# Down weights of the expert pairs issued by ScalarE instead of SyncE

**Trace summary.** The page is one execution under the profiler, slowest core; times in us unless marked ns, Lnnn a source line. Parts: engine busy times, 40 slices in busy tenths (PEclk is TensorE's granted clock), DMA queues, the critical chain, the costliest instruction groups (busy, mean ns, idle before and its releaser), DMA issues. The chain is left out here.

```text
span 3226.4 us, 36702 instructions
## 1 busy us (share of the span) xinstructions
PE 2939.0 (91%) x14204; PEld 2201.3 (68%) x14204; DVE 1852.1 (57%) x2542; ACT 1160.4 (36%) x1707; POOL 361.4 (11%) x398
## 2 busy tenths in 40 slices
PE   7998777999999898887786699999999999999998
PEld 7887764666778586332232687788888888888887
DVE  4124856886753685111111753756784778787878
ACT  3442335665343441100001422135542363434344
POOL 0001013211100000111111200001110011111110
PEclk8998989999999999999998799999999999999999
DMA  3111100001631138999997422146766555566663
GB/s 101 44 51 14 11 15 1 1 1 48 162 124 56 41 72 346 420 420 420 420 420 323 174 66 55 66 143 164 177 144 202 150 118 118 124 128 127 124 131 91
DMA packets 183069, 468.67 MB, mean 145 GB/s; under 512 B 48432, under 2 KB 62384, under 8 KB 155376
## 3 DMA queue, kind: packets, MB, share of 16 engines
q1 hardware_dynamic: 134176, 367.94, 31.2%
q0 software_dynamic: 47584, 94.40, 15.4%
q10 hardware_dynamic: 1152, 4.19, 0.3%
HBM read 438.68 MB, written 45.41 MB: 150 GB/s over the span
## 5 line engine op out<-in xcount | busy, mean ns | idle before, releaser
L2217 PE MATMUL mlp_ps<-mlp_w_ring,mlp_a_ring 128*128 128x512 f32 x1680 | 382.8, 389 | 1.9 <-PEq L580 1.9
L2217 PEld LDWEIGHTS mlp_ps<-mlp_w_ring,mlp_a_ring 128*128 128x128 f32 x1680 | 315.0, 188 | 67.4 <-issue 2.3
L2217 PE MATMUL mlp_ps<-mlp_a_ring,mlp_w_ring 128*128 128x512 f32 x1344 | 306.4, 389 | 1.3 <-ACT mlp_normed L4791 1.3
L2217 PEld LDWEIGHTS mlp_ps<-mlp_a_ring,mlp_w_ring 128*128 128x128 f32 x1344 | 252.0, 188 | 53.6 <-issue 1.5
L3516 PE MATMUL ffn_ps<-moe_wgu,moe_rowsT 128*64 128x512 f32 x1024 | 240.2, 624 | 42.8 <-DMA moe_wgu<-in_moe_w_up_dram 20.8
L2107 ACT ACTIVATE mlp_w_ring<-mlp_raw 128x1024 fp32r<-128x1024 f32 x126 | 133.6, 1060 | 346.6 <-PE mlp_ps L2217 325.9
L3552 DVE TENSOR_TENSOR moe_hid<-ffn_ps,moe_gated 128x256 f32<-128x256 f32 x32 | 13.6, 424 | 402.7 <-ACT moe_gated L3564 402.7
L2217 PE MATMUL gates_ps<-gates_a_ring,gates_w_ring 128*128 128x512 f32 x1008 | 229.0, 389 | 0.4 <-issue 0.4
L2121 DVE TENSOR_TENSOR mlp_w_ring<-mlp_raw,mlp_w_ring 128x1024 fp32r<-128x1024 f32 x126 | 154.0, 1222 | 113.9 <-ACT mlp_w_ring L2107 113.3
L2217 PEld LDWEIGHTS gates_ps<-gates_a_ring,gates_w_ring 128*128 128x128 f32 x1008 | 189.1, 188 | 39.9 <-issue 0.8
L3516 PEld LDWEIGHTS ffn_ps<-moe_wgu,moe_rowsT 128*64 128x64 f32 x1024 | 78.3, 143 | 184.2 <-issue 159.0
(11 more groups left out here) (611 smaller groups left out, 5898.8 us busy)
## 6 DMA issues: line engine op xcount, KB each, us to landing
moe_wgu<-in_moe_w_gate_dram SPq DMA_DIRECT2D x64, 1024.0 KB, 27.8
moe_wgu<-in_moe_w_up_dram SPq DMA_DIRECT2D x64, 1024.0 KB, 28.6
moe_wd<-in_moe_w_down_dram SPq DMA_DIRECT2D x64, 1024.0 KB, 28.0
mlp_raw<-in_w_ff_dram POOLq DMA_DIRECT2D x80, 512.0 KB, 6.2
mlp_raw<-in_w_ff_dram SPq DMA_DIRECT2D x64, 512.0 KB, 3.7
m_w_raw<-in_w_in_dram SPq DMA_DIRECT2D x48, 256.0 KB, 2.8
mix_w_raw<-in_w_in_dram SPq DMA_DIRECT2D x40, 256.0 KB, 2.6
gates_raw<-in_w_in_dram POOLq DMA_DIRECT2D x20, 512.0 KB, 8.3
```

Source lines behind the costliest of these rows:

```text
L2217: ins = self.nc.tensor.matmul(self.ps[:, 4 * banks + tile], l, r, start=(opens and h == k == n == 0), stop=(h == k == 1 and n == 2), skip_ ...
```

**Starting point.**

| what | before |
|---|---|
| median of 3 runs (lowest to highest) | 3229.61 us (3224.57 to 3229.8) |
| profiled execution: its own time, its span | 3228.18 us, 3226.4 us |
| TensorE matmuls busy, share of the span | 2939.0 us, 91% |
| VectorE, ScalarE, GpSimd busy | 1852.1, 1160.4, 361.4 us |
| HBM read, written | 438.68 MB, 45.41 MB |
| first and last start of a matmul of the up product | 1265.5 us, 1752.1 us |
| down weight loads: number, size, median time from issue to landing | 64, 1024 KB, 28.0 us |

**Computes.**

```python
def expert_block(args):
    xb, e = args
    hb = jax.nn.silu(xb @ w_gate[e]) * (xb @ w_up[e])   # w_gate, w_up: 1024 x 256, float32
    return hb @ w_down[e]                               # w_down: 256 x 1024
...
out = lax.map(expert_block, (rows.reshape(n_blocks, MOE_BLOCK, D), block_e)).reshape(-1, D)
contrib = out[dest] * w_sorted[:, None].astype(out.dtype)
```

**Patch.** SyncE no longer issues down weights for pairs 3 to 31. ScalarE issues those of pair n + 3 in program order behind its evacuation of block n. For pairs 0 to 2, and in the blocks for overflow, all is as it was.

```diff
@@ load_expert_weights
     for h in range(parts):
         for i in range(2):
             load_half(sp, a, weights, w, parts, expert, h, i)
-    before[1]()
-    load_down(sp, a, weights, w, parts, expert)
+    if before[1]:
+        before[1]()
+        load_down(sp, a, weights, w, parts, expert)
@@ ExpertBlocks.sync
         def body(n, b, use):
             if not isinstance(n, int) or n >= 3:
-                self.steps.load_weights(sp, n, b, n * 2)
+                st = self.steps
+                load_expert_weights(sp, st.a, (st.wgu, st.wd, st.gu_in, st.d_in), b, 2, n * 2,
+                                    (lambda: wait_for(sp, st.up_done, n - 2), None))
@@ ExpertBlocks.scalar
         def body(n, b, use):
             st.gate(act, n, b)
             st.take_result(act, n, b, use)
+            if nxt := ahead(n, b, use, 3):
+                load_down(act, st.a, (st.wgu, st.wd, st.gu_in, st.d_in), nxt[1], 2, nxt[0] * 2)
```

**Estimate beforehand.** The prediction took the DMA engines to bound the expert stage. It added 4.9 us for a later last up product to 3229.6 us and subtracted 0, giving 3234.5 us; it predicted 3234 us, range 3223 to 3243 us.

**After the run.** The kernel needs nearly the same time, 0.17% more.

| | before | after |
|---|---|---|
| median of 15 runs each | 3227.72 us | 3232.36 us |
| lowest to highest | 3221.52 to 3230.11 us | 3225.95 to 3237.67 us |
| ratio, 95% interval | | 1.0017 [1.0010, 1.0025] |
| profiled execution, its time and span | 3228.18 us, 3226.4 us | 3237.64 us, 3235.9 us |

What follows compares the result with a forecast made beforehand.

Steps and rivals of the forecast that it cites:

- the DMA engines are the limit: Expert stage, 1280 to 1720 us: every DMA engine is busy throughout, together moving 418 to 420 GB/s; no issuing engine limits.
- two queues carry no more bytes than one: Expert stage loads: the change removes no bytes, engines stay full, and the last byte still lands about 1750.5 us.
- ScalarE has room for the issues: Expert stage: ScalarE can take 2 of 6 issues per pair, as it idles 10.78 us before pair 30's gate.
- the down weights overtake: Last pair's loads: down weights on their own queue pass its gate and up weights, so up weights land last.
- The step that was off: Last pair's up product waits for the last up weights, starting near 1750.5 us instead of 1745.61 us.
- the 4.9 us: End of the expert stage: the later start of the last pair's up product, added whole to the kernel's time.
- the total would move by 0.15%: Whole kernel: 3229.6 + 4.9 - 0 = 3234.5 us, 0.15% more.
- A slowdown of over 0.2%: Whole kernel: the outcome slower by over 0.2%, chance 0.33.
- The sum: Whole kernel: 3229.6 us plus 4.9 us minus 0 gives 3234.5 us.
- The other side: Expert stage: two queues feed engines better, 1% of 440 us being 4.4 us; 3225 us; faster by over 0.2%, chance 0.17.

Runs made afterwards that it cites:

- the issuers exchanged: The kernel after the change, but from pair 3 ScalarE issues gate and up weights and SyncE down weights; 3230.67 us against 3227.06 us before, ratio 1.0011 [1.0000, 1.0023].

**Why the prediction was right, and where its sum was off.**

The main cause: the expert stage is bound for most of its length by loads at 418 to 421 GB/s before and after, and moving the down weights to a queue of their own changed only which bytes come first. The down weights, for which nothing had waited, land 12.3 us after their issue instead of 28.0 us, the up weights 33.2 us instead of 28.6 us. When the loads run out, the up product of the last pair but one starts 10.0 us late, and the stage ends 6.8 us late in the trace; the whole program took 5.5 us more (ratio 1.0017 [1.0010, 1.0025]). With the down weights of the last four pairs alone put back behind their gate and up weights, the stage took 493.04 us, against 492.90 us before the change and 499.70 us after it; with the last two pairs alone moved, it took 501.06 us (some 1.7 us of it a lower granted clock) and the kernel 1.0024 [1.0011, 1.0037] of the time before.

- That the DMA engines are the limit and two queues carry no more bytes than one held: 193.07 MB between 1280 and 1740 us before and 193.12 MB after, 420 GB/s in both. The Trainium skill says the same under "DMA: Bandwidth & Descriptors", section "Issuing engines are not separate DMA queues": all issuers' transfers run on the same 16 engines, and a second issuer saves only issuing time. The trace agrees: SyncE's median issue of up weights fell from 2.12 us to 0.43 us, and the kernel became no faster by it.
- That ScalarE has room for the issues held: the two issues of a pair take 0.82 us, inside the 7.01 us that ScalarE idles ahead of the next pair's gate, and its evacuations still start about 0.05 us behind the down product. With the issuers exchanged the stage was 6.05 us longer than before, so it does not matter which engine issues.
- That the down weights overtake held: they land 12.3 us after their issue, against 28 to 33 us on the queue with the gate and up weights, and 12.7 us when SyncE's queue was the one that held them alone. The same page of the Trainium skill, section "Queues, rings and completion order", states that each engine takes turns between the queues that have work. The landing times agree with it.
- The step that was off is the size, and the pair that sets it. The prediction let the last pair's up product wait for the last byte, near 1750.5 us, and took the 4.9 us from there. In the trace the transfers end just before 1752 us, the last up load is recorded as landed at 1752.7 us, and the last up product starts at 1754.59 us without any wait for it. What comes late is the pair before (pair 30; the last is 31): its gate and up weights, the last of which landed at 1742.0 us, have both last pairs' down weights ahead of them, four loads of 1024 KB, 4.19 MB, which at 420 GB/s are 10.0 us, and its up product is 10.0 us late by the trace. Then TensorE runs two blocks without a stop: its last two up products start 12.5 us apart (1742.07 and 1754.59 us), where before they were 15.7 us apart (1729.88 and 1745.61 us) as the loads still set the pace. So 10.0 - 3.2 = 6.8 us reach the end. The forecast let the last pair's down weights pass only that pair's own gate and up weights; they also pass those of the pair before. No backlog from earlier pairs is needed for that: with only the last two pairs' down weights moved, pair 30's up product was 9.7 us late as well.
- That the total would move by 0.15% came out as 0.17%. The fine agreement is partly luck, as the trace's term is 6.8 us and not 4.9 us, and the measured 5.5 us have an interval of 3.2 to 8.1 us. A slowdown of over 0.2%, to which a chance of 0.33 was given, is not excluded by it. The sum also began from 3229.6 us, the median of three runs, where 15 runs give 3227.72 us.
- The other side, two queues that feed the engines 1% better, did not occur: no stretch in the middle of the stage shows a higher rate than before.

**What to carry to other kernels.**

Where one queue already kept the DMA engines full, a second queue added no capacity; it changed which bytes came first. What got ahead was the smaller stream, alone on its queue, and not the stream that was moved: with the gate and up weights moved to ScalarE instead, the down weights left behind on SyncE's queue still landed first, in 12.7 us against 28.8 and 33.7 us. So before a stream gets a queue of its own, ask which of the two will get ahead and whether anything waits for it; and look at the last pieces of a stage, where a late load can no longer be made up for. Here none of the splits tried was shown to beat a single queue in order of use, and the cost of such a split could be shown with the last few pieces alone. Whether a waited-for stream would gain from a queue of its own was not tested.

**What the runs showed that was not expected.**

The cost does not grow with the work that is moved: with the down weights of 2 pairs of 29 moved, the last two, the stage was 8.2 us longer (some 1.7 us of it a lower granted clock), with all 29 it was 6.8 us longer, and with 25 moved and the last four in order 0.14 us. With all moved, the up products ran about 10 us late for most of the stage (TensorE first waited for up weights four blocks sooner), and hardly any of that was lost where the engines had bytes to move and the order was mended before they ran out.

Much of the scatter between executions seems to come from ahead of this stage; no two traces of one kernel were taken that would show it. Its first up product started between 1261.73 and 1270.03 us in six traces whose program up to there is the same, a spread of 8.3 us, while from the last evacuation to the end of the span all six took 1468.1 to 1470.3 us. Three of the four further kernels could not be decided by their times (intervals of 0.23 to 0.28% for an effect of 0.17%), but by the length of the stage, which the late or early start does not touch. What moves the start was not looked into.
